# A pair's scores as two 64-row products in two banks, in the two sparse-attention layers of a one-core kernel

**Profile.** The page is one execution under the profiler, slowest core; times in us unless marked ns, Lnnn a source line. Parts: engine busy times, 40 slices in busy tenths (PEclk is TensorE's granted clock), DMA queues, the critical chain, the costliest instruction groups (busy, mean ns, idle before and its releaser), DMA issues.

```text
span 1493.5 us, 20600 instructions
## 1 busy us (share of the span) xinstructions
PE 1385.5 (93%) x7688; PEld 1164.8 (78%) x7688; DVE 1215.9 (81%) x1479; ACT 865.8 (58%) x1222; POOL 109.9 (7%) x116
## 2 busy tenths in 40 slices
PE   3999999999989899999998899999999999999992
PEld 2878778887778777998886787888888888888781
DVE  7979758697686647989877538999999999999995
ACT  2535545455454545344345646788787888787771
POOL 1000000000010000000000005011011011010101
PEclk9989999999999999999999999999999999999996
DMA  9946625476265714778783118999999999997872
GB/s 398 362 170 253 250 99 187 166 268 240 106 240 233 267 57 170 282 284 325 297 345 124 57 77 334 356 385 377 384 391 374 385 377 382 395 373 299 331 289 99
DMA packets 61551, 402.73 MB, mean 270 GB/s; under 512 B 6535, under 2 KB 9735, under 8 KB 15117
## 3 DMA queue, kind: packets, MB, share of 16 engines
q1 hardware_dynamic: 52560, 379.45, 65.4%
q10 hardware_dynamic: 7020, 15.17, 2.8%
q0 software_dynamic: 1872, 6.82, 1.3%
HBM read 392.49 MB, written 8.91 MB: 269 GB/s over the span
## 4 chain that ended last, share of the span: by engine, by line
PE 63%; DVE 23%; ACT 7%; DMA 3%; issue 3%; POOL 0%; ACTq 0%; DVEq 0%; POOLq 0%; SPq 0%
PE PS L911 17%; PE PS L913 17%; PE PS L912 17%; DVE w_lo L2371 10%; DVE acc L2394 3%; DMA raw<-in_ws 3%; ACT w_hi L1744 2%; PE PS L1082 1%; PE PS L1102 1%; DVE h_lo L2435 1%; PE PS L992 1%; PE PS L1091 1%; PE PS L1402 1%; PE PS L1032 1%; PE PS L923 1%
## 5 line engine op out<-in xcount | busy, mean ns | idle before, releaser
L2371 DVE TENSOR_TENSOR w_lo<-raw,w_hi 128x2048 fp32r<-128x2048 f32 x231 | 534.4, 2313 | 38.8 <-ACT w_hi L1744 29.5
L1744 ACT ACTIVATE w_hi<-raw 128x2048 fp32r<-128x2048 f32 x231 | 438.1, 1915 | 131.5 <-DMA raw<-in_ws 81.1
L911 PE MATMUL PS<-w_hi,h_hi 128*128 128x512 f32 (+2 forms) x812 | 331.3, 408 | 9.5 <-DVE w_lo L2371 3.3
L913 PE MATMUL PS<-w_hi,h_lo 128*128 128x512 f32 (+2 forms) x812 | 315.5, 389 | 0.0
L912 PE MATMUL PS<-w_lo,h_hi 128*128 128x512 f32 (+2 forms) x684 | 264.6, 387 | 0.0
L911 PE MATMUL PS<-h_hi,w_hi 128*128 128x256 f32 x776 | 228.2, 294 | 4.4 <-DVE h_lo L2435 1.3
L913 PE MATMUL PS<-h_hi,w_lo 128*128 128x256 f32 x776 | 219.8, 283 | 0.0
L912 PE MATMUL PS<-h_lo,w_hi 128*128 128x256 f32 x776 | 219.7, 283 | 0.0
L2394 DVE SCALAR_TENSOR_TENSOR acc<-raw,cs,acc 128x512 f32<-128x512 f32 x252 | 189.5, 752 | 8.9
L911 PEld LDWEIGHTS PS<-w_hi,h_hi 128*128 128x128 f32 x812 | 153.6, 189 | 48.9 <-issue 7.5
L913 PEld LDWEIGHTS PS<-w_hi,h_lo 128*128 128x128 f32 x812 | 153.3, 189 | 31.7
(11 more groups left out here) (342 smaller groups left out, 1865.2 us busy)
## 6 DMA issues: line engine op xcount, KB each, us to landing
raw<-in_ws SPq DMA_DIRECT2D x303, 1024.0 KB, 6.3
raw_rows<-in_ws SPq DMA_DIRECT2D x28, 1024.0 KB, 6.0
raw_gates<-in_ws SPq DMA_DIRECT2D x28, 1024.0 KB, 6.5
y_rows<-ysb ACTq DMA_DIRECT2D x10, 512.0 KB, 7.7
rp<-in_rp ACTq DMA_DIRECT2D x8, 384.0 KB, 5.4
ckb<-in_ck ACTq DMA_DIRECT2D x2, 1024.0 KB, 7.6
y_rows<-ones ACTq DMA_DIRECT2D x3, 512.0 KB, 5.1
x<-in_x SPq DMA_DIRECT2D x1, 1024.0 KB, 13.3
```

What stands on the lines that cost most here:

```text
L911: t.matmul(out, lhs[0], rhs[0], start=start, stop=False, skip_group_check=True)
L913: return t.matmul(out, lhs[1], rhs[0], start=False, stop=stop, skip_group_check=True)
L1744: a.activation(wh[:, SPL_AT[e.phase][i], :], raws[r], ACT.Copy).then_inc(*e.inc("hi"))
L2371: v.tensor_tensor(wls[r], raws[r], wh[:, s, :].bitcast(F32), ALU.subtract).then_inc(*e.inc("raw_used"))
```

**Timings so far.**

| | us |
|---|---|
| median of 3 runs (lowest, highest) | 1497.46 (1490.18, 1500.74) |
| the profiled execution | 1495.59 |
| its span on the core | 1493.5 |
| PE busy | 1385.5 (93%) |
| PEld busy | 1164.8 (78%) |
| DVE busy | 1215.9 (81%) |
| ACT busy | 865.8 (58%) |
| POOL busy | 109.9 (7%) |

**Reference program.**

```python
u = h @ w_in                                   # queries, keys, values, gates
# branch "moba": 8 heads of 64, each with its own keys
s_own = einsum('hqd,hkd->hqk', q, k_own)
s_own = where(d_own >= 0, s_own - slope_m * d_own, NEG)
o_m   = einsum('hqb,hbd->hqd', softmax(s_own), v_own)
# branches "sel" and "win": 8 heads of 64 on two shared key groups
s_s = einsum('gjqd,gqnbd->gjqnb', qg, ksb) - slope_n * d_s
s_w = einsum('gjqd,gkd->gjqk',   qg, kwb) - slope_n * d_w
o_n = g0 * o_c + g1 * softmax(s_s) @ vsb + g2 * softmax(s_w) @ vwb   # o_c: compressed keys
y   = concat([o_m * silu(zm), o_n * silu(zn)]) @ w_out
```

**Modification.** Keys are kept once: `km` [128, 4, 256] and `ksw` [128, 2, 256] take the place of `kmz` and `kswz`, and the zeros, their two memsets on POOL and the wait for them go. ACT copies a bank of keys in one instruction of 128 partitions where it took two of 64. A pair's scores are two products: head 0 from partitions 0 to 63 into bank 4, head 1 from partitions 64 to 127 into bank 5, each of nk columns. Every pair uses both banks now, so `scores(i)` waits for the logits of pair i - 1. `turn_y(0, 0, 4)` goes from the head of tick 22 to its end and waits for the last pair's logits, as bank 4 is in use until then.

```diff
         qm = take("qm", [P, 4, S])
-        kmz = take("kmz", [P, 4, 2, S])
+        km = take("km", [P, 4, S])
...
-        kswz = take("kswz", [P, 2, 2, S])
+        ksw = take("ksw", [P, 2, S])
...
-                        u["q"], u["k"] = qm[:, j, tok], kmz[:, j, :, 0:nk]
+                        u["q"] = [qm[a * HD:(a + 1) * HD, j, tok] for a in range(2)]
+                        u["k"] = [km[a * HD:(a + 1) * HD, j, 0:nk] for a in range(2)]
...
-                        u["q"], u["k"] = qn[:, j, tok], kswz[:, w, :, 0:nk]
+                        u["q"] = [qn[a * HD:(a + 1) * HD, j, tok] for a in range(2)]
+                        u["k"] = [ksw[a * HD:(a + 1) * HD, w, 0:nk] for a in range(2)]
...
-            g.memset(kmz[:], 0.0).then_inc(*e.inc("zeros"))
-            g.memset(kswz[:], 0.0).then_inc(*e.inc("zeros"))
...
                 def scores(i):
                     u = PAIRS[i]
-                    if i >= 2:
-                        pe.wait_ge(*e.at("logits", 2 * (i - 1)))
-                    t.matmul(PS[:, PS_S[i % 2], 0:2 * u["nk"]].rearrange("p (a k) -> p a k", a=2), u["q"], u["k"],
-                             start=True, stop=True).then_inc(*e.inc("scores"))
+                    if i >= 1:
+                        pe.wait_ge(*e.at("logits", 2 * i))
+                    for a in range(2):
+                        last = t.matmul(PS[:, PS_S[a], 0:u["nk"]], u["q"][a], u["k"][a], start=True, stop=True)
+                    last.then_inc(*e.inc("scores"))
...
-                    if i == 22:
-                        pe.wait_ge(*e.at("y", 3))
-                        pe.wait_ge(*e.at("logits", 2 * 23))
-                        turn_y(0, 0, 4)
...
                     if i == 1 or i >= 1 and not PAIRS[i - 1]["first"]:
                         values(i - 1)
+                    if i == 22:
+                        pe.wait_ge(*e.at("y", 3))
+                        pe.wait_ge(*e.at("logits", 2 * 24))
+                        turn_y(0, 0, 4)
...
-                        if l == 0:
-                            act.wait_ge(*e.at("zeros", 0))
                         b = LAY_BANK[1]
-                        for g in range(2):
-                            r = slice(g * HD, (g + 1) * HD)
-                            ins = a.activation(kswz[r, :, g, :], PS[r, b, :].rearrange("p (w s) -> p w s", w=2), ACT.Copy)
-                        ins.then_inc(*e.inc(f"bank{b}"))
+                        a.activation(ksw[:], PS[:, b, :].rearrange("p (w s) -> p w s", w=2),
+                                     ACT.Copy).then_inc(*e.inc(f"bank{b}"))
...
-                            for g in range(2):
-                                r = slice(g * HD, (g + 1) * HD)
-                                ins = a.activation(kmz[r, 2 * i:2 * i + 2, g, :],
-                                                   PS[r, b, :].rearrange("p (k s) -> p k s", k=2), ACT.Copy)
-                            ins.then_inc(*e.inc(f"bank{b}"))
+                            a.activation(km[:, 2 * i:2 * i + 2, :], PS[:, b, :].rearrange("p (k s) -> p k s", k=2),
+                                         ACT.Copy).then_inc(*e.inc(f"bank{b}"))
...
                         v.tensor_tensor_reduce(lgp[:, i % 3, k * n:(k + 1) * n], u["bias"],
-                                               PS[:, PS_S[i % 2], k * n:(k + 1) * n], SLOPE[h], 3e38,
+                                               PS[:, PS_S[k], 0:n], SLOPE[h], 3e38,
                                                ALU.add, ALU.min, mn(c)).then_inc(*e.inc("logits"))
```

More of the change, by code:

```diff
@@ L368 @@
     "z_tanh": {"lay": 4},
-    "zeros": {"pre": 2},
     "zeros_na": {"na": 2},
```

**Outcome.** The edit cost 0.67% of the run time.

| | us |
|---|---|
| the kernel before, median of 6 runs (lowest, highest) | 1493.26 (1490.18, 1500.74) |
| the changed kernel, median of 6 runs | 1503.99 (1500.85, 1506.67) |
| ratio, 95% interval | 1.0067, 1.0048 to 1.0087 |
| profiled execution of the changed kernel, its span | 1503.97, 1501.8 |
| profiled execution of before, its span | 1495.59, 1493.5 |

The change costs 0.67%, about 10.0 us of 1493 (7.2 to 13.0); the two profiled spans differ by 8.3. The same changed kernel timed again later gave 1.0059 (1.0036 to 1.0083), 8.8 us.

What follows compares the result with a forecast made beforehand. PE was taken as the main bound, DVE from tick 8 to 12. Terms of 4.3 us in layer 0 and 2.5 in layer 1 made 6.8, a median near 1504; range 1499 to 1510, for 8 in 10 1495 to 1517.

Steps and rivals of the forecast that it cites:

- The products: Each pair's scores on PE: two side by side, 0.83 us for 0.91 at 512 columns, 0.61 for 0.49 at 256.
- one after the other: Rival: a pair's two products do not overlap, losing 0.35 us at 512 columns, 0.33 at 256; 1517 us; chance 0.18.
- the free passage: Rival: products side by side, 128-row work joins without a gap, gaining 0.4 or 0.2 us a pair; 1494.6 us; chance 0.17.
- The overlap of loads: Second load of each float32 product on PE: taken as covered, nothing added; uncovered, it would cost some 3 us in all.
- The heads: Start of each layer: scores(1) waits for the first logits, delaying cmp1 by 3.0 us in layer 0, 1.2 in layer 1.
- Ticks 1 to 7: PE in each layer: three 256-column pairs lose 0.12 us each, four 512-column pairs gain 0.08 each; counted as 0.
- Tick 11: PE waits 1.0 us for pair 11's logits before scores(12), covered by 1.09 us spare in tick 12; cost nothing.
- Ticks 13 to 18: PE in each layer: four 256-column pairs lose 0.12 us each, two 512-column pairs gain a little; 0.4 us lost.
- Ticks 19 and 20: scores(20) and scores(21) wait for DVE's logits, so turn_probs(20) comes 1.1 us later in each layer.
- Last two pairs: PE at the end of each layer's pairs: each gains 0.08 us; entered as -0.2 us a layer.
- The copies, the zeros, `turn_y`: ACT's saved bank copies, POOL's dropped memsets and the later turn_y(0, 0, 4) in tick 22: no effect on the time.
- the clock: Rival: low-clock stretches in layer 0's head, 5.0 us before, shift by 2.5 either way; chance 0.10, shared with anything unseen.

Runs made afterwards that it cites:

- the wait alone: Kernel before with only scores(i + 1) made to wait for the logits of pair i; ratio to the kernel before 1.0065 (1.0040 to 1.0090).
- mending the waits: Changed kernel with scores(1) moved inside cmp1 in both layers, and scores(20), scores(21) behind the first output-projection piece; ratio to the kernel before 1.0013.
- the heads mended: Changed kernel with scores(1) moved behind the sixth of cmp1's sixteen products in both layers; ratio to the kernel before 1.0037 (1.0019 to 1.0056).
- ticks 19 and 20 mended: Changed kernel with scores(20) and scores(21) moved behind the first output-projection piece, ahead of turn_probs; ratio to the kernel before 1.0050 (1.0025 to 1.0076).

**Why the prediction was right, and where it was off.**

The time (1504.0 forecast, 1503.99 measured) agrees better than it deserves. The forecast was 6.8 us on one execution, 0.45%; the measured ratio is 0.67% (0.48 to 0.87) and 0.59% (0.36 to 0.83), with a median of before that came out lower: the sum fell short by some 2 to 3 us, the starting point was 4 too high, and that the two meet at 1504 is luck. By its steps:

- **The products.** Side by side, with a passage on each side: 0.08 gained a pair of 512 columns, as forecast. A pair of 256 columns loses 0.13 (forecast 0.12) behind `values`, 0.19 behind other work, which the forecast did not set apart. The rival "one after the other" falls by the couples of records, the free passage by the gaps.
- **The overlap of loads.** The forecast added nothing for them. After the change L911's load starts at 200.41, inside L910's matmul (200.31, 0.50 long), on the same rows, and its matmul at 200.64. The Trainium skill, "TensorE: Matmul & The Clock Gate", Part 3, has in its list of what overlaps that a load overlaps running matmuls only where the row group differs; the trace differs from that here as it did in the earlier trace rows.
- **The heads.** Forecast 3.0 and 1.2; the start of `cmp1` measured 2.7 to 3.0 and 0.95. Layer 1's term was 0.25 too large, most of it since the first pair's own product is shorter too (0.49 by its records, where it is 0.67 with 128 rows in the run of the wait alone), and its logits end sooner: 1.41 us behind its start in place of 1.60.
- **Ticks 1 to 7.** Forecast 0. By the same measure, in layer 1, pairs 2 and 8 lose 0.19 and 0.13, and pairs 3 to 7 gain 0.07, 0.28, 0.09, 0.13 and 0.03: 0.3 gained. How much of it is left behind DVE's stretch no run shows; it is not in the sum below.
- **Tick 11.** Covered, as forecast, and shown by an experiment. The wait is 0.58 and not 1.0, since PE comes later by the 0.13 to 0.19 that pairs 8, 10 and 11 lose. The prediction's sign of it, that the idle time in tick 12 should be gone, was not quite met: 0.32 is left.
- **Ticks 13 to 18.** Forecast 0.4; from the sum's product of tick 12 to `scores(19)` it is 0.60 and 0.62 longer, mostly by the 0.13 and 0.19 that pairs 17 and 18 lose and by pair 16, which is 0.33 longer where its like lose 0.13: a wait of some 0.2 at one of the two level handovers that were counted as nothing (the run of the wait alone has 0.19 there).
- **Ticks 19 and 20.** Forecast 1.1; measured 1.03 and 1.02. Last two pairs: forecast -0.2, measured -0.12.
- **The copies, the zeros, `turn_y`.** Nothing that shows, as forecast: the wait alone has the change's ratio.

The terms as measured come to 2.71 + 0.60 + 1.03 - 0.12 = 4.2 in layer 0 and 0.95 + 0.62 + 1.02 - 0.12 = 2.5 in layer 1, 6.7 against the forecast's 6.8. **The step that was mis-sized is the clock.** The prediction left it out of the sum and put it at 2.5 us either way, in layer 0's head alone. Two things were off. What the low stretches of layer 0 cost before was not 5.0 us: `cmp1` to `turn_probs(0)` took 8.51 there and 6.66 at the higher level in layer 1, and the second stretch cost 1.2, so about 3. And the clock falls in other places too. After the change `cmp1` and the pieces behind it in layer 1 ran at the lower level in both profiles, 2.0 us more, while the low stretch that both profiles of before have later in that layer, 1.2 us, is gone. At the end of layer 1 the two profiles of the changed kernel are 5.4 and 8.8 behind, where the terms give 6.7, and what follows took 3 us longer in the first and 2 us less in the second. Over the executions timed, 2 to 3 us of the 9 to 10 are not in the sum of the waits; that is inside the interval of the later measurement (5.4 to 12.4 us) and just outside that of the first (7.2 to 13.0).

What stays open is whether those belong to the change. For it: layer 1's head fell in both profiles of the changed kernel and with the wait alone, and in neither of the two of before, which have a shorter low stretch further on; mending the waits gave back 7 to 8 us where they account for 4.6. Against it: with the heads mended and no wait there it fell too, with ticks 19 and 20 mended, and the head's wait still there, it didn't; the steps in the second block came in the kernel before as well; and the intervals of the ratios are 2 to 4 us wide on either side.

**What to carry to other kernels.**

Two products of half the rows side by side save their columns and pay a passage on each side, here 0.4 us a pair in all: worth 0.08 us at 512 columns, a loss at 256 unless smaller products follow. When a buffer is no longer used in turn, look for each place where its reader comes late, and for what is queued behind the wait; a wait in front of a long stage on the path costs in full, and one that ends in another wait costs nothing. Moving the waiting instruction behind work that doesn't need it gives back most of such a loss without giving up the change.

**What the runs showed of the chip.**

- The granted clock falls at different places in executions of one kernel: after the same wait of 1.13 us the same six products took 0.43 us each in one profile of the changed kernel and 0.23 in another. Those two executions are 3.4 us apart at the end of layer 1 and 1.6 at the end of the program, the other way round.
- It falls also where PE does not stand idle: in the kernel before it is 0.58 from 286 to 290 us, with PE busy all of these 4 us and all of the 22 before them.
- A shorter profiled span is not a faster kernel at this size: 1491.4 against 1493.5, and a ratio of 1.0018 over the timed runs.
- Four unread products ahead of a stage did not keep it at full clock: the stage began at 77.04, and the granted clock was 1.00 from 78 to 79 us and 0.53 from 79 to 80. In the kernel before the stage began at 76.85, and the clock was 0.51 from 77.6 to 84.6.
